# State-space stage of a two-block layer: order of latents, time steps, states and first output tiles

### Which function is being tuned?

```
def ssd_mixer(h, h0_f, h0_b, w_in, conv_w, conv_b, ..., norm_w, w_out):
    zxbcdt = h @ w_in
    z = zxbcdt[..., :D_INNER]
    xbc = silu(dwconv1d(zxbcdt[..., D_INNER:D_INNER + SSD_CONV_DIM], conv_w, conv_b))
    dt = zxbcdt[..., D_INNER + SSD_CONV_DIM:]
    xs, Bm, Cm = split(xbc)                     # 16, 8 and 8 chunks of 128 channels
    dt_f = softplus(dt[..., :SSD_HEADS] + dt_bias_f)
    dt_b = softplus(dt[..., SSD_HEADS:] + dt_bias_b)
    y_f, hf = ssd_chunked(xs, dt_f, A_f, Bm, Cm, h0_f)
    y_b, hb = ssd_chunked(flip(xs), flip(dt_b), A_b, flip(Bm), flip(Cm), h0_b)
    y = y_f + flip(y_b) + d_skip[:, None] * xs
    y = rmsnorm(y.reshape(n, l, D_INNER) * silu(z), norm_w)
    return y @ w_out, hf, hb
```

### What was edited?

Five things are done, all in the mixer, with the arithmetic as it was.

1. PE makes chunks 0 and 1 of the context, the gate's columns for banks 0 and 1, chunks 2 and 3, the columns for banks 2 and 3, and then both turns.
2. The steps of time are cut into four parts, which DVE runs ahead of the taps of chunks 3, 4, 5 and 6. The sums of time move to steps 10 and 11.
3. PE turns chunk 23 into rows between the two halves of the first read-out. States 0 and 1 stand between read-outs 1 and 2, states 2 and 3 between read-outs 2 and 3, 4 to 7 behind; ACT's copies and DVE's products follow that order. PE no longer waits for all eight banks ahead of the heads.
4. `w_swo[1]` moves to a place that is free once the fourth group of heads is done; ACT converts and POOL subtracts slab 1 ahead of the last head.
5. Slab 0 of the output waits for one bank at a time, in the order 0, 2, 1, 3, with the last pair of heads ahead of bank 3.

```
-        w_swo = [... for at in (10240, 12288, 14336, 16384)]
+        w_swo = [... for at in (10240, 4096, 14336, 16384)]
...
             lo_swo(0)
+            lo_swo(1)
             add_squares(6)
-            for j in range(1, 4):
+            lo_swo(2)
+            lo_swo(3)
+            add_squares(7)
+            for j in range(4, 7):
                 lo_swo(j)
-            add_squares(7)
-            lo_swo(4)
-            lo_swo(5)
             rstd(second=True)
...
-            lo_swo(6)
             lo_swo(7)
...
-            def steps_of_time():
+            def steps_of_time(part):
+                if part == 0:
+                    softplus_arguments(u, m, s)
+                elif part == 1:
+                    v.wait_ge(S["e_ready"], L.took("e_ready"))
+                    step(v.tensor_scalar(z2, e, 2.0, None, ALU.add))
+                    step(v.reciprocal(z2, z2))
+                    step(v.tensor_tensor(z, e, z2, ALU.mult))
+                elif part == 2:
+                    step(v.tensor_tensor(z2, z, z, ALU.mult))
+                    step(v.tensor_scalar(s, z2, 1.0 / 17, None, ALU.mult))
+                    series(s, z2, (15, 13, 11, 9))
+                else:
+                    series(s, z2, (7, 5, 3))
+                    rates(m, z, s)
...
             for j in range(24):
-                if j == 3:
-                    steps_of_time()
-                if j == 7:
+                if 3 <= j < 7:
+                    steps_of_time(j - 3)
+                if j == 11:
                     sums_of_time()
...
-            for g in range(4, SG):
+            for g in range(4):
                 states(g)
+            read_out(0)
+            read_out(1)
+            states(4)
+            states(5)
+            read_out(2)
+            states(6)
+            states(7)
+            read_out(3)
...
+            read_out(0)
+            read_out(1)
+            state(0)
+            state(1)
+            read_out(2)
+            state(2)
+            state(3)
+            read_out(3)
+            for g in range(4, SG):
+                state(g)
...
                 if q == SH - 2:
                     copy_out(7, head_kept, bank[7][:, 0:T])
+                    hi_swo(1)
...
                 if q == SH:
-                    a.wait_ge(S["m_ready"], SH)
-                    hi_swo(1)
                     a.wait_ge(S["h0_used"], 1)
                     hi_swo(2)
...
-            for c in range(4):
-                pe.wait_ge(free_of(c), frees(c))
-                half(c, bank[c][:, 0:T], *ctx, True)
-                if c == 1:
-                    turn(xn2, 0)
             for j in range(4):
-                for c in (2 * j, 2 * j + 1):
-                    ins = pe.matmul(bank[j][...], mod_col(0, 2, c, 1)..., ident[:, :], ...)
-                fill(ins, j, "act")
+                pe.wait_ge(free_of(j), frees(j))
+                half(j, bank[j][:, 0:T], *ctx, True)
+                if j % 2:
+                    for b_ in (j - 1, j):
+                        for c in (2 * b_, 2 * b_ + 1):
+                            ins = pe.matmul(bank[b_][...], mod_col(0, 2, c, 1)..., ident[:, :], ...)
+                        fill(ins, b_, "act")
-            turn(xn2, 1)
+            for tt in range(NT):
+                turn(xn2, tt)
...
                 for c in range(2):
                     ins = half(24 + 2 * j + c, bank[j][:, c * T:(c + 1) * T], *lat, True)
+                    if j == 0 and c == 0:
+                        chunk_to_rows(23)
...
-            for b_ in (0, 1, 2, 3, 4, 5, 6, 7):
-                pe.wait_ge(free_of(b_), frees(b_))
...
-            for b_ in (0, 1, 2, 3):
-                pe.wait_ge(free_of(b_), frees(b_))
...
-                if j == 1:
-                    two_heads(SH // 2 - 1)
...
+                if j == 0:
+                    for tt, h in ((0, 0), (1, 0), (0, 1), (1, 1)):
+                        if (tt, h) == (1, 1):
+                            two_heads(SH // 2 - 1)
+                        pe.wait_ge(free_of(2 * tt + h), frees(2 * tt + h))
+                        swo_tile(0, tt, (0, 1), (h,), tt == 0 and h == 0)
+                    continue
```

More of the change, by code:

```diff
@@ L803, in heads4, with read_out @@
                 return ap.rearrange("p t (h e) -> p t h e", h=4)
-            for g in range(4):
-                states(g)
-            for j in range(4):
+            def read_out(j):
                 v.wait_ge(S["pre0_ready"], L.took("pre0_ready"))
@@ L1139, in more_scalar, with state @@
                         S["conv_done" if j == 3 else "a_step"], 1)
[L1140 removed]
+            def state(g):
                 copy_out(4 + g % 4, h0T[:, g, :])
+            read_out(0)
[8 more added lines that the diff above has]
+                state(g)
             def turned(g):
@@ L1407, in more_tensor, with chunk_to_rows @@
             marks["conv"] = mark("dve")
-            for j in range(24 + 2):
+            def chunk_to_rows(k):
+                b = 4 + k % 4
+                pe.wait_ge(S["cact_ready"], L.took("cact_ready"))
+                pe.wait_ge(free_of(b), frees(b))
+                for n in range(2):
+                    ins = pe.transpose(bank[b][:, n * P:(n + 1) * P],
+                                       cact[:, k % 4, n * P:(n + 1) * P], ident[:, :])
+                fill(ins, b, "act")
+            for j in range(24 + 1):
                 if j == 1:
@@ L1461, in more_tensor, with state @@
                     ins = half(24 + 2 * j + c, bank[j][:, c * T:(c + 1) * T], *lat, True)
+                    if j == 0 and c == 0:
+                        chunk_to_rows(23)
+                        marks["xs"] = mark("act")
                 fill(ins, j, "act", "dve")
-            marks["states"] = mark("act")
-            for g in range(SG):
+            def state(g):
                 b = 4 + g % 4
@@ L1475, in more_tensor @@
                 fill(ins, b, "act")
-            for b_ in (0, 1, 2, 3, 4, 5, 6, 7):
-                pe.wait_ge(free_of(b_), frees(b_))
+            read_out(0)
+            read_out(1)
+            marks["states"] = mark("act")
+            state(0)
+            state(1)
+            read_out(2)
+            state(2)
+            state(3)
+            read_out(3)
+            for g in range(4, SG):
+                state(g)
             pe.wait_ge(S["conv_done"], L.took("conv_done"))
```

42 lines of the change are left out of this document (16 added, 26 removed).

### What did one profiled run look like?

One profiled execution on the slowest core, in us unless ns is written; L12 is line 12 of the kernel. 1 busy time (PEld: TensorE's weight loads), 2 busy tenths in 40 slices (PEclk: granted clock), 3 DMA queues, 4 the chain that ended last, 5 costly groups with the idle time before them and its releaser, 6 DMA issues.

```text
span 2019.2 us, 33951 instructions
## 1 busy us (share of the span) xinstructions
PE 1901.2 (94%) x13633; PEld 1690.0 (84%) x13633; DVE 1077.0 (53%) x1502; ACT 996.4 (49%) x1703; POOL 1249.4 (62%) x585
## 2 busy tenths in 40 slices
PE   7989999999999989999998899999889999989997
PEld 7879798887999866879978787877679988959996
DVE  5472246633610172145556655688449943947971
ACT  4654345543444463436653454578645535535542
POOL 8758466787888504559895343100669886218885
PEclk9999999999999999999999899999999999989999
DMA  7435378864555534445552222344345554225552
GB/s 265 145 129 206 109 283 305 317 259 175 198 188 188 204 131 168 166 163 191 189 196 100 69 99 84 125 147 167 127 151 184 184 183 156 89 86 174 187 188 104
DMA packets 49218, 342.32 MB, mean 170 GB/s; under 512 B 5264, under 2 KB 7312, under 8 KB 8144
## 3 DMA queue, kind: packets, MB, share of 16 engines
q1 hardware_dynamic: 47440, 331.02, 45.5%
q0 software_dynamic: 1664, 9.70, 1.2%
HBM read 339.65 MB, written 1.05 MB: 169 GB/s over the span
## 4 chain that ended last, share of the span: by engine, by line
PE 71%; DVE 10%; POOL 8%; ACT 5%; issue 4%; DMA 0%; DVEq 0%; POOLq 0%; SPq 0%; ACTq 0%
PE bank L1831 12%; PE bank L1768 11%; PE bank L1771 11%; PE bank L1774 11%; POOL w_lo L2339 7%; PE bank L1881 3%; PE bank L1806 2%; PE bank L1809 2%; PE bank L1811 2%; PE bank L1353 2%; PE bank L1356 2%; PE bank L1355 2%; PE bank L1587 2%; DVE arena L765 2%; ACT arena L1181 1%
## 5 line engine op out<-in xcount | busy, mean ns | idle before, releaser
L2339 POOL TENSOR_TENSOR w_lo<-ring,w_hi 128x1024 fp32r<-128x1024 f32 x404 | 979.2, 2450 | 298.5 <-ACT w_hi L2949 280.9
L1768 PE MATMUL bank<-x_hi,w_hi 128*128 128x256 f32 x2176 | 615.3, 283 | 18.1 <-POOL w_lo L2339 13.6
L1774 PE MATMUL bank<-x_lo,w_hi 128*128 128x256 f32 x2176 | 611.5, 281 | 0.0
L2949 ACT ACTIVATE w_hi<-ring 128x1024 fp32r<-128x1024 f32 x448 | 448.7, 1051 | 284.6 <-DMA ring<-slabs_dram 277.9
L1771 PE MATMUL bank<-x_hi,w_lo 128*128 128x256 f32 x1824 | 513.7, 282 | 0.0
L1768 PEld LDWEIGHTS bank<-x_hi,w_hi 128*128 128x128 f32 x2176 | 418.8, 192 | 29.0 <-issue 28.3
L1774 PEld LDWEIGHTS bank<-x_lo,w_hi 128*128 128x128 f32 x2176 | 414.4, 190 | 0.0
L1771 PEld LDWEIGHTS bank<-x_hi,w_lo 128*128 128x128 f32 x1824 | 348.1, 191 | 0.0
L2871 ACT ACTIVATE arena<-bank 128x512 f32<-128x512 f32 (+1 forms) x179 | 98.6, 563 | 278.3 <-PE bank L1774 194.8
L458 POOL TENSOR_TENSOR w_lo<-ring,w_half 128x1024 fp32r<-128x1024 f32 x32 | 76.8, 2407 | 111.3 <-ACT w_half L1069 111.3
L2339 POOL TENSOR_TENSOR w_hi<-ring,w_hi 128x1024 fp32r<-128x1024 f32 x44 | 104.4, 2394 | 44.9 <-ACT w_hi L2949 44.9
(11 more groups left out here) (365 smaller groups left out, 3655.6 us busy)
## 6 DMA issues: line engine op xcount, KB each, us to landing
ring<-slabs_dram SPq DMA_DIRECT2D x308, 1024.0 KB, 4.8
lnrow<-ln_dram POOLq DMA_DIRECT2D x6, 1024.0 KB, 6.6
arena<-slabs_dram SPq DMA_DIRECT2D x4, 1024.0 KB, 8.4
xt<-xT_dram SPq DMA_DIRECT2D x1, 1024.0 KB, 5.8
xt<-memT_dram SPq DMA_DIRECT2D x1, 1024.0 KB, 12.0
x<-x_dram SPq DMA_DIRECT2D x1, 1024.0 KB, 13.7
arena<-ctx_dram POOLq DMA_DIRECT2D x1, 1024.0 KB, 7.0
lnrow<-ln_dram POOLq DMA_DIRECT2D x2, 512.0 KB, 4.7
```

What stands on the lines that cost most here:

```text
L1768: ins = pe.matmul(dst, wh[:, k, c], src[0][:, k, :], start=(k == 0 and (ch == 0 or not both)), stop=False, skip_group_check=both)
L1774: ins = pe.matmul(dst, wh[:, k, c], src[1][:, k, :], start=False, stop=(k == KC - 1), skip_group_check=both)
L2339: pool.tensor_tensor(dst[:, c], ring[:, s, c], w_hi[:, s, c].bitcast(F32), ALU.subtract).then_inc(S["lo_ready"], 1)
L2949: a.activation(w_hi[:, g % RING, c], ring[:, g % RING, c], ACT.Copy) \
```

### What were the times without the change?

| what | us |
|---|---|
| median of 3 runs | 2014.28 |
| lowest and highest run | 2013.37, 2018.67 |
| profiled execution | 2021.36 |
| its span, first to last instruction | 2019.2 |
| PE busy, DVE busy | 1901.2, 1077.0 |
| ACT busy, POOL busy | 996.4, 1249.4 |

### What happened to the run time?

Faster: a run takes 1.2% less time than it did.

The changed kernel takes 1987.95 us (median of 4 runs, 1986.69 to 1995.88) against 2013.82 (4 runs, 2012.27 to 2018.67): a ratio of 0.9876, 95% interval 0.9854 to 0.9898, or 25.9 us less. Predicted were 1989.0 us and 25.3 less. In a second comparison 6 runs of the same kernel against 11 of the kernel before gave 0.9871 (0.9844 to 0.9899).

The account below looks back on a forecast made before the run. The stage was taken as bound by PE's work plus its waits and the low clock behind them. Savings of 5.3 + 8.8 + 4.0 + 7.2 = 25.3 us took the 2014.28 us median to 1989.0; range 1984 to 1998, 1 wider each way.

Parts of the forecast that it names:

- Part 1: Latents turned last: PE's 3.67 us wait for the first turn and the low clock behind it go; gain 5.3 us.
- Part 2: Steps of time in four parts: PE's 6.91 us wait and 1.9 of low clock go; gain 8.8 us.
- costs nothing either way: Moving the sums of time from step 6 to step 10 was priced at no gain and no loss.
- Part 3: Read-out and states ahead of the heads: PE's 4.08 us wait shrinks, DVE's chain then bounds; gain 4.0 us.
- the meeting: POOL's subtractions beside DVE's two-SBUF-tile products: about 2 us lost at the states, 3.2 around the last heads.
- Part 4: Output begun bank by bank: waits and low clock of 10.4 us go, 3.2 lost to DVE's delay; gain 7.2 us.
- Sum: All four parts of the change together: 25.3 us less, predicted time 1989.0 us.
- (a): No engine gets in another's way in read-out and output: sum 30.2 us, time 1984; chance 0.16.
- (b): Gain moves on: DVE's chain ahead of the heads and output contention eat most; sum 18 us, time 1996; chance 0.15.
- (c): Taps of chunks 4 to 6 still late, steps-of-time split gives nothing: sum 16.5 us, time 1998; chance 0.05.
- (d): Given back: PE waits for the next network's first weights; time about 2012, no change told; chance 0.05.
- (e): Slower: read-out and states run at 1.2 GHz throughout, up to 40 us more, time 2029; chance 0.03.

Follow-up runs that it names:

- u2_sums_back: The changed kernel with the sums of time back at step 6, steps of time still in four parts; executed once, stage 398.2 us against 390.4.
- u1_pool_back: The changed kernel with POOL's second slab of low halves behind the seventh squares again; executed once, stage 390.2 us against 390.4.
- p1 to p4: The kernel before with one of the change's four parts each; ratios to the kernel before 0.9962, 0.9928, 0.9971 and 0.9962.
- p3_states: The kernel before with only chunk 23 inside the first read-out half and states between read-out halves; ratio 0.9971 to the kernel before.
- v3_best: The changed kernel with ACT's first taps and some copies ahead of SiLUs, POOL's slab 1 behind the seventh squares, chunk 23 one context chunk later; 1991.69 us.

### Why was the prediction right, point by point?

- **Part 1**, 5.3: 5.4 in the trace, 5.2 alone. The turns no longer wait, and the 1.86 for the split latents stayed, as said.
- **Part 2**, 8.8: 11.1, alone 10.4. The mechanism held: four parts at the times given, no late chunk, no wait in steps 5 to 8. The term "1.9 at the low clock" was right for the one step that it priced. Wrong was "costs nothing either way" for the sums of time. Before, the granted clock had been back at 1.00 (the window 1142 to 1146 has 0.93) and fell a second time within the sums, which begin at 1146.20 (two windows of before, columns of the earlier trace rows):

```profile
1146.00:1150.00 4.00, 4.00 (x34) 3.96 (x32) 2.40 (x4) 2.34 (x4) 1.76 (x2) 0.92 0.00 0
1150.00:1154.00 4.00, 4.00 (x25) 2.45 (x26) 3.34 (x7) 1.00 (x3) 2.10 (x1) 0.65 0.02 4
```

  From the sums' first matmul to the next transposes it took 5.78 us before and 4.61 after (1164.51 to 1169.12), and the step behind 6.20 against 5.83. These 1.5 us are what the sum put at nothing. With the wait right ahead of the sums the fall costs more: 7.54 instead of 4.61 in u2_sums_back (1138.35 to 1145.89).
- **Part 3**, 4.0: 3.5 in C, near the end with the meeting (3.4). The meeting's "about 2" was 4.94 - 2.87 = 2.07. DVE's chain was 34.4 us; I had set 34 as the line beyond which the forecast is wrong, and it is over that by 0.4, for half a microsecond of gain. The sum has DVE start the heads, and so holds PE's wait there (3.6) without naming it; not in it is the 1.1 of low clock behind that wait, in D. Another sign of being wrong, a clock of 0.50 for more than one step, is just about reached there: by the two windows of after it lasts some 5.7 us from the heads' start, against 5.76 for a step.
- **Part 4**, 7.2: 8.8. DVE's delay was as priced: the three stretched instructions lose 4.0 us together (said 3.9), though one of them to the squares. The new wait is 1.8 (said 2.2), as PE asks for the product 4.8 us behind the last but one pair of heads and not 4.3, and the "about 1 at the low clock" didn't come; the clock stayed at 1.00. "10.4 without the meeting" is borne out by u1_pool_back: E 57.9, 10.5 under before, 0.4 of that behind the output.
- **Sum**, 25.3: 27.7 in the stage. By part the forecast was off by -0.1, -2.3, +0.5 and -1.6, and by +1.1 for D. In the medians 25.9 came out, closer than the sum deserves, as the medians carry the scatter of the rest. That scatter is also wider than the 6 us that the prediction took for no change: 31 runs of the kernel before lie between 2009.85 and 2032.56.
- **The rivals.** (a), nobody in another's way, fell: both meetings are in the trace. (b), the gain moves on, fell: C and E kept 12.3, and 11.2 once the low clock in D is taken off. (c) fell with the taps' ends. (d), given back, fell: p1 to p4 add up and the next network starts earlier by all of it. (e) fell: the low level lasts under 8 us.
- **The Trainium skill's** rule, that a VectorE instruction with two SBUF inputs contends with GpSimd ("GPSIMD Engine Reference", "Key points"), foretold both meetings, and the trace agrees (products of 0.69 us took 1.66 to 2.77). The total doesn't bear it out: the 28.5 that the prediction names without the rule is nearer to the stage's 27.7 than 25.3 is. "SBUF — State Buffer", section "Who interferes with whom", adds that one with at most one SBUF input, outside the 2-port modes, doesn't contend: the trace agrees for taps that read a bank (sixteen take 8.25 us beside POOL, eight take 4.11 without it).

### What carries over to other kernels?

When an engine's work is split and dealt out, the places to price are the meetings it makes: here a DVE product of two SBUF tiles that met an instruction of POOL lasted 1 to 2 us longer, and moving one pair of transposes by 1.4 us turned one meeting into four. A wait's price is the wait plus the low clock in the work behind it: 3.8 us of wait just ahead of 48 small matmuls cost 7.2. Read such parts from the stage in the trace, as the time of single runs scatters by more than most of them.

### What did the runs show of the hardware?

**A second pace at the full clock.** In the networks' loops of 256-column matmuls, the trace's start-to-start time is 113.3 ns in some executions and 117.8 in others, at a granted clock of 1.00 and no wait; within one network it doesn't change. Before and then after, windows inside the second and the fourth network (PE's count is in the first bracket):

```profile
930.00:970.00 40.00, 40.00 (x355) 40.00 (x355) 22.38 (x38) 25.15 (x33) 35.20 (x16) 1.00 0.53 193
1850.00:1890.00 40.00, 40.00 (x342) 40.00 (x341) 36.16 (x22) 20.43 (x28) 35.12 (x15) 1.00 0.51 184
```

```profile
930.00:970.00 40.00, 40.00 (x342) 40.00 (x341) 22.96 (x38) 25.16 (x33) 34.72 (x15) 1.00 0.52 186
1850.00:1890.00 40.00, 40.00 (x356) 40.00 (x355) 36.08 (x22) 21.74 (x30) 36.91 (x15) 1.00 0.55 201
```

The kernel before has the longer pace in its last two networks, the profile of after in its first two, and another profile of the same changed kernel in its last two, as before. So the code doesn't set it. Over the fourteen profiles the rest of the program takes 1590.7 to 1596.2 us with no network at the longer pace (five), 1593.6 to 1599.0 with one (four) and 1601.1 to 1605.5 with two or three (five). So most of the difference between profiles outside the stage goes with it, up to 15 us, and also that the stage of after starts at 1089.79 and that of before at 1079.54 though no instruction ahead of it differs. For the runs without a profile it isn't shown, and what sets the pace is open.

**The clock behind a wait.** A wait of 3.6 us ahead of the heads was followed by the low level in five profiles (0.50 in the window shown of after) and by a granted clock of 1.00 in p3_states. At the sums of time the clock fell in all five profiles that have them at step 6, and in two of the eight that have them at step 10. In u2_sums_back a wait of 3.8 stands right ahead of them; in the other four of the five the wait of 6.9 lies one step ahead, and the clock had been back at 1.00 between. Instructions that no edit touched thus took up to 3 us longer in one profile than in another; what decides it is open.

**The unit of the meeting** is one instruction: a DVE product of two SBUF tiles that comes while POOL subtracts two SBUF tiles stands until that POOL instruction has ended, and the next product beside the next POOL instruction stands again (2.77 and 2.73 us, two rows of DVE's timeline in v3_best, each cut out by itself). A product that is already running when POOL begins isn't held: in v3_best the third of the eight runs from 1244.90 to 1245.60, its 0.69 us, though POOL begins at 1245.26.

```profile
1245.63 2.77 DVE L808 TENSOR_TENSOR arena<-arena 128x512 f32<-128x512 f32 x1
```

```profile
1248.43 2.73 DVE L808 TENSOR_TENSOR xt<-arena 128x512 f32<-128x512 f32 x1
```
